# First modulation of a two-block transformer kernel: fp32 products straight from the landed weights, in four column groups

### What does this kernel compute?

```python
def _rmsnorm(x, w):
    return x * rsqrt(mean(x * x, axis=-1, keepdims=True) + EPS) * w
...
# _layer, layer 0
shift, scale, gate = jnp.split(silu(c) @ w_mod + b_mod, 3, axis=-1)       # (2048) @ (2048, 6144)
hx = _rmsnorm(x, norm_w) * (1 + scale[:, None]) + shift[:, None]
mod_c = silu(c_ctx) @ w_mod[:, :n_mod * d] + b_mod[:n_mod * d]
hc = _rmsnorm(ctx, norm_w) * (1 + mod_c[d:2 * d]) + mod_c[:d]
... = _split_in(hx @ w_in)                                                 # and hc @ w_in
```

### Which lines change?

The first modulation leaves the common stream of pieces. Its weights land in a ring of eight slots (`mod_raw`, in the memory that `w_hi` and `w_lo` take later) and are multiplied as they are, fp32 by fp32, without a split. The stationary operand is 32 columns wide (two useful), and the row block decides in which of four groups of 32 columns of the array, and so in which 32 partitions of the PSUM bank, a product is summed. A product with a matrix of group sums adds the four groups and turns the rows into columns at once. The squares of `xT` are added by VectorE, and two products with ones are left where there were sixteen. The orders of ScalarE and VectorE in this stage are written out anew.

```diff
-    ("mod0", 8, 8, 1024), ("in0_conv", 7, 8, 1024), ("in0_ret", 8, 8, 1024),
+    ("in0_conv", 7, 8, 1024), ("in0_ret", 8, 8, 1024),
...
+RING = 8
+GROUPS = 4
+A_AFTER = {18: 0, 24: 1, 30: 2, 38: 3, 46: 4, 54: 5, 60: 6, 63: 7}
 TURN_AT = {8 * i + 10: i for i in range(7)}
-A_AFTER = {20: 0, 28: 1, 36: 2, 44: 3, 52: 4, 60: 5}
 BANK_AFTER = {24 + 8 * j + 2 * t: (j, t) for j in range(5) for t in range(4)}
...
+        mod_raw = sb(modulation, "mod_raw", [P, RING, 1024])
+        modulation.close()
         w_hi = sb(top, "w_hi", [P, SLOTS, 1024], F32R)
...
# SyncE
+            for q in range(LAST):
+                if q >= RING:
+                    sp.wait_ge(s["mod_eaten"], q - RING + 1)
+                sp.dma_start(mod_raw[:, q % RING, :], a["w_mod0"][q, :, :]).then_inc(mod_in[q % RING], 16)
+                if q in A_AFTER:
+                    j = A_AFTER[q]
+                    if j > 1:
+                        sp.wait_ge(s["a_lo_split"], j - 1)
+                    sp.dma_start(a_raw[:, j % 2, :], a["w_first"][j, :, :]).then_inc(a_in[j % 2], 16)
...
# ScalarE: one straight order in place of a loop with a split per piece
+            A(cvec[:, 0:2 * KT], msb[:, 0:2 * KT], ACT.Silu).then_inc(s["c_done"], 1)
+            for h in range(8):
+                first_squares(h)
+            act.wait_ge(s["c_done"], 1)
+            mod_copy(0)
+            act.wait_ge(s["loads_c"], 32)
+            act.wait_ge(s["norm_sum"], 1)
+            A(zflat, aux[2][:, :], ACT.Sqrt, bias=col("eps"), scale=1.0 / D).then_inc(s["norm_root"], 1)
+            mod_copy(1)
+            a_split(0)
+            for half in range(2):
+                first_affine(0, half)
+                first_high(0, half)
...
             def mod_copy(i):
-                act.wait_ge(eaten, 8 * i + 8)
+                act.wait_ge(s["mod_eaten"], 8 * i + 8)
...
-                A(msb[0:4, :], aux[i % 2][0:4, :], ACT.Copy).then_inc(s["md_c"], 1)
+                A(msb[:], aux[i % 2][:, :], ACT.Copy).then_inc(s["md_c"], 1)
...
# VectorE
+            V.tensor_reduce(out=group_sum, in_=mat("ident").rearrange("p (g n) -> p n g", g=GROUPS)[:, 0:2, :], axis=AX.X, op=ALU.add).then_inc(s["sel_done"], 1)
+            for h in range(1, 8):
+                dve.wait_ge(s["sq_done"], h + 1)
+                if h > 1:
+                    dve.wait_ge(s["sq_used"], h - 1)
+                V.tensor_tensor(out=squared[0], in0=squared[0], in1=squared[square_of[h]], op=ALU.add).then_inc(s["sq_used"] if h < 7 else s["sq_total"], 1)
...
# TensorE
             for q in range(LAST):
-                for h in SUM_AT.get(q, ()):
-                    first_sum(h)
+                if q == 8:
+                    pe.wait_ge(s["sq_total"], 1)
+                    for j in range(2):
+                        ins = mm(aux[2][:, :], mat("ones"), squared[0][:, j * 512:(j + 1) * 512], start=(j == 0), stop=(j == 1))
+                    ins.then_inc(s["norm_sum"], 1)
...
-                pe.wait_ge(lo_split, q + 1)
+                pe.wait_ge(mod_in[q % RING], 16 * (q // RING) + 16)
                 for j in range(2):
                     kt = 2 * k + j
-                    for w_part in (w_hi, w_lo):
-                        ins = mm(aux[i % 2][:, :], c_parts[:, 4 * kt:4 * kt + P], w_part[:, q % SLOTS, j * 512:(j + 1) * 512],
-                                 start=(kt == 0 and w_part is w_hi), stop=(kt == KT - 1 and w_part is w_lo))
-                ins.then_inc(eaten, 1)
+                    g0 = 32 * (kt % GROUPS)
+                    ins = mm(aux[i % 2][g0:g0 + 32, :], cvec[:, 2 * kt:2 * kt + 32], mod_raw[:, q % RING, j * 512:(j + 1) * 512],
+                             start=(kt < GROUPS), stop=(kt >= KT - GROUPS), tile_position=(0, g0))
+                ins.then_inc(s["mod_eaten"], 1)
```

More of the change, by code:

```diff
@@ L50 @@
 LAST = 64
-SQUARE_AT = {1: [0], 2: [1, 2], 3: [3, 4], 4: [5], 5: [6], 6: [7]}
-SUM_AT = {4: [0], 5: [1], 6: [2, 3], 7: [4, 5], 8: [6, 7]}
-COPY_AT = {8 * i + 8: i for i in range(8)}
+RING = 8
+GROUPS = 4
+A_AFTER = {18: 0, 24: 1, 30: 2, 38: 3, 46: 4, 54: 5, 60: 6, 63: 7}
 TURN_AT = {8 * i + 10: i for i in range(7)}
[L55 to L60, removed]
-A_AFTER = {20: 0, 28: 1, 36: 2, 44: 3, 52: 4, 60: 5}
 BANK_AFTER = {24 + 8 * j + 2 * t: (j, t) for j in range(5) for t in range(4)}
@@ L186, in build @@
         raw = sb(top, "raw", [P, SLOTS, 1024])
+        modulation = ExitStack()
+        mod_raw = sb(modulation, "mod_raw", [P, RING, 1024])
+        modulation.close()
         w_hi = sb(top, "w_hi", [P, SLOTS, 1024], F32R)
@@ L213, in build @@
         cvec = sb(layer, "cvec", [P, 2 * KT + P])
-        c_parts = sb(layer, "c_parts", [P, 4 * KT + P], F32R)
+        group_sum = sb(layer, "group_sum", [P, 4 * KT + P])[:, 0:2]
         modT = sb(layer, "modT", [P, 2, 32])
@@ L303, in sem @@
             return S[name]
+        mod_in = [sem(f"mod_in{i}") for i in range(RING)]
         raw_in = [sem(f"raw_in{i}") for i in range(SLOTS)]
@@ L313, in build @@
         for n in ("side_col half_a half_d side_used side_sum side_T loads_c loads_p loads_f act_chain dve_chain pool_chain "
-                  "consts lgx lgd cx cz csplit a_hi_split a_lo_split a_eaten sq_done sq_used x_scaled md_c md_T md_d mg_s mg_d mg_w mg_in mg1_in norm_sum norm_root norm_rstd xs_a xs_d tmp_a tmp_d "
+                  "consts lgx lgd cx cz c_done sel_done mod_eaten sq_total a_hi_split a_lo_split a_eaten sq_done sq_used x_scaled md_c md_T md_d mg_s mg_d mg_w mg_in mg1_in norm_sum norm_root norm_rstd xs_a xs_d tmp_a tmp_d "
                   "wide_in xT_ready h_hi_ready h_ready cv_y cv_q cv_done cf_s cf_q cf_r y_scaled "
@@ L339, in build @@
             done_a[name], done_d[name] = na, nd
-            evacuated = {"mod0": 0, "in0_conv": 8, "proj": 0}.get(name, c)
+            evacuated = {"in0_conv": 8, "proj": 0}.get(name, c)
             nd += evacuated
@@ L398, in build @@
                    scores[:, 0:1024], scores[:, 1536:2560]]
+        square_of = [0] + [1 + h % 3 for h in range(7)]
         zflat = scores[:, 1024:1536]
@@ L484, in fetch @@
                     sp.dma_start(raw[:, slot, 0:w], a["w_" + name][SLOTS * group + slot, :, :]).then_inc(raw_in[slot], 16)
[L485 to L490, removed]
                 def fetch_side(piece, side_slot, first=False):
@@ L515, in _ @@
                 looped = 11 if name == "in0_ret" else groups
[L516 to L519, removed]
+                if groups > 1:
                     with sp.Fori(begun, looped) as i:
@@ L678, in first_squares @@
                     act.wait_ge(s["sq_used"], h - 3)
-                A(squared[h % 4], X[:, h * 1024:(h + 1) * 1024], ACT.Square).then_inc(s["sq_done"], 1)
+                A(squared[square_of[h]], X[:, h * 1024:(h + 1) * 1024], ACT.Square).then_inc(s["sq_done"], 1)
             def a_split(j):
@@ L963, in mod_copy @@
             def mod_copy(i):
-                act.wait_ge(eaten, 8 * i + 8)
-                if i == 0:
-                    act.wait_ge(s["csplit"], 2)
-                else:
+                act.wait_ge(s["mod_eaten"], 8 * i + 8)
+                if i > 0:
                     act.wait_ge(s["md_T"], i)
-                A(msb[0:4, :], aux[i % 2][0:4, :], ACT.Copy).then_inc(s["md_c"], 1)
+                A(msb[:], aux[i % 2][:, :], ACT.Copy).then_inc(s["md_c"], 1)
             act.sem_inc(free_a, 1)
@@ new lines, in _ @@
+            for h in range(8):
[10 more added lines that the diff above has]
+                first_high(0, half)
+            mod_copy(2)
@@ new lines, in _ @@
+            a_split(1)
+            a_split(2)
+            mod_copy(3)
+            act.wait_ge(s["loads_p"], 16)
+            A(lg[:], lg[:], ACT.Exp).then_inc(s["lgx"], 1)
+            for half in range(2):
+                first_affine(1, half)
+                first_high(1, half)
+            a_split(3)
+            mod_copy(4)
+            a_split(4)
+            mod_copy(5)
+            for half in range(2):
+                first_affine(2, half)
+                first_high(2, half)
+            a_split(5)
@@ L1001, in _ @@
+            mod_copy(6)
+            a_split(6)
             mod_copy(7)
-            a_split(6)
             for half in range(2):
@@ L1005, in _ @@
                 first_high(3, half)
-            split(LAST, 0)
+            split(0, 0)
             a_split(7)
-            for p in (LAST + 1, LAST + 2):
-                split(p, p % SLOTS)
+            for p in (1, 2):
+                split(p, p)
             norm = 0
@@ L1587, in _ @@
             V.memset(cvec[:, 2 * KT:2 * KT + P], 0.0).then_inc(s["cz"], 1)
[L1588 to L1593, removed]
+            dve.wait_ge(s["loads_c"], 32)
+            V.tensor_reduce(out=group_sum, in_=mat("ident").rearrange("p (g n) -> p n g", g=GROUPS)[:, 0:2, :], axis=AX.X, op=ALU.add).then_inc(s["sel_done"], 1)
[4 more added lines that the diff above has]
```

(61 more changed lines are left out.)

### Where does the old version spend its time?

How to read it: one execution, slowest core, us unless ns; L and a number is a source line. 1 busy time by engine, 2 the same in 40 slices (tenths; PEclk the granted TensorE clock), 3 DMA queues, 4 the chain that set the end, 5 groups by cost and what they waited for, 6 DMA issues and landing times.

```text
span 2914.5 us, 41064 instructions
## 1 busy us (share of the span) xinstructions
PE 2865.1 (98%) x14517; PEld 2452.7 (84%) x14517; DVE 1806.0 (62%) x2333; ACT 1349.2 (46%) x1897; POOL 120.5 (4%) x130
## 2 busy tenths in 40 slices
PE   7999999999999999999999999999999999999999
PEld 4678888888888889998888899998888888888887
DVE  5878888878775346654446666665645554544465
ACT  6732222343443235434445567665544444434464
POOL 0000000010110000001111100000000000000000
PEclk9999999999999999999999999999999999999999
DMA  7855555445564326543334655556555555566655
GB/s 277 298 212 187 188 192 182 163 155 171 182 209 174 101 95 195 181 151 114 109 109 137 183 169 157 182 166 190 169 189 187 191 189 187 189 202 193 195 179 172
DMA packets 144778, 515.23 MB, mean 177 GB/s; under 512 B 16768, under 2 KB 16824, under 8 KB 142752
## 3 DMA queue, kind: packets, MB, share of 16 engines
q1 hardware_dynamic: 141264, 495.01, 52.2%
q0 software_dynamic: 3408, 18.77, 1.8%
HBM read 511.49 MB, written 2.22 MB: 176 GB/s over the span
## 4 chain that ended last, share of the span: by engine, by line
PE 90%; ACT 3%; DVE 3%; issue 2%; DMA 2%; POOL 0%; SPq 0%; ACTq 0%; DVEq 0%
PE main L1855 66%; PE main L1848 16%; PE aux L1805 2%; DMA raw<-in_w_mod 1%; PE aux L2010 1%; PE aux L2019 1%; ACT w_hi L630 1%; DVE w_lo L1121 1%; PE aux L2133 1%; PE aux L2096 1%; PE main L2115 1%; DVE gates L1187 0%; PE aux L2070 0%; ACT gates L668 0%; PE main L2233 0%
## 5 line engine op out<-in xcount | busy, mean ns | idle before, releaser
L1121 DVE TENSOR_TENSOR w_lo<-raw,w_hi 128x1024 fp32r<-128x1024 f32 (+1 forms) x836 | 1012.0, 1213 | 844.9 <-ACT w_hi L630 834.6
L630 ACT ACTIVATE w_hi<-raw 128x1024 fp32r<-128x1024 f32 (+1 forms) x836 | 859.0, 1031 | 1258.3 <-PE main L1855 938.7
L1855 PE MATMUL main<-w_hi,act_hi 128*128 128x512 f32 (+1 forms) x1408 | 531.1, 377 | 2.9 <-DVE scores L1366 1.5
L1855 PE MATMUL main<-w_hi,act_lo 128*128 128x512 f32 (+1 forms) x1408 | 522.0, 371 | 0.0
L1855 PE MATMUL main<-w_lo,act_hi 128*128 128x512 f32 (+1 forms) x1408 | 521.7, 371 | 0.0
L1855 PE MATMUL main<-w_hi,h_all 128*128 128x512 f32 x1664 | 519.7, 391 | 0.9 <-ACT pp L1089 0.9
L1855 PEld LDWEIGHTS main<-w_hi,h_all 128*128 128x128 f32 x1664 | 312.4, 188 | 65.7 <-DVE h_all L1314 1.3
L1855 PE MATMUL main<-w_hi,quarters 128*128 128x384 f32 (+1 forms) x1280 | 357.4, 351 | 0.0
L1855 PE MATMUL main<-w_lo,h_all 128*128 128x512 f32 x832 | 323.8, 389 | 0.0
L1848 PE MATMUL main<-act_hi,w_hi 128*128 128x256 f32 (+1 forms) x960 | 320.6, 334 | 2.1 <-DVE act_lo L1227 1.3
L1848 PE MATMUL main<-act_lo,w_hi 128*128 128x256 f32 (+1 forms) x960 | 319.2, 333 | 0.0
(11 more groups left out here) (299 smaller groups left out, 2702.9 us busy)
## 6 DMA issues: line engine op xcount, KB each, us to landing
raw<-in_w_ffn_up SPq DMA_DIRECT2D x176, 512.0 KB, 3.4
gates<-in_w_side SPq DMA_DIRECT2D x128, 512.0 KB, 3.6
raw<-in_w_in_ret SPq DMA_DIRECT2D x128, 512.0 KB, 4.2
raw<-in_w_in_conv SPq DMA_DIRECT2D x120, 512.0 KB, 4.1
raw<-in_w_out SPq DMA_DIRECT2D x96, 512.0 KB, 3.5
raw<-in_w_ffn_down SPq DMA_DIRECT2D x88, 512.0 KB, 4.2
raw<-in_w_mod SPq DMA_DIRECT2D x64, 512.0 KB, 4.5
raw<-in_w_sb SPq DMA_DIRECT2D x64, 384.0 KB, 3.2
```

The source lines that it names most:

```text
L630: A(w_hi[:, slot, 0:w], raw[:, slot, 0:w], ACT.Copy).then_inc(hi_split, 1)
L1121: V.tensor_tensor(out=w_lo[:, slot, 0:w], in0=raw[:, slot, 0:w], in1=w_hi[:, slot, 0:w].bitcast(F32), op=ALU.subtract).then_inc(lo_split, 1)
L1855: ins = mm(bank[:, c0:c1], x, w_part[:, slot, j * n + c0:j * n + c1], start=(k == 0 and j == 0 and i == 0), stop=(k == per - 1 and j == 1 ...
```

### How long did it take before?

| | before |
|---|---|
| time, median of 3 | 2915.72 us (2915.59 to 2917.03) |
| span of the profiled execution | 2914.5 us |
| PE busy | 2865.1 us (98%) |
| DVE busy | 1806.0 us (62%) |
| ACT busy | 1349.2 us (46%) |
| chain that ended last, by engine | PE 90%, ACT 3%, DVE 3%, issue 2%, DMA 2% |
| w_mod transfers | 64 of 512.0 KB, median 4.5 us from issue to landing |

### What did the forecast say?

Weight supply and hand-overs, not TensorE, were taken to bound the first stage; with splits gone and eight pieces under way, transfer takes 132 us, 18 less than 150, giving 2898 us, range 2888 to 2915.

### Did it help?

Change in run time: -1.2%.

The changed kernel takes 2879.98 us (median of 4, 2879.13 to 2880.48) beside 2915.65 us for the kernel before (median of 4): a ratio of 0.9877, 95% interval 0.9865 to 0.989, or 35.7 us less.

A forecast was written before the change was run, and what follows sets the result against it.

The forecast's parts named there:

- the weight supply and the hand-overs: First stage of the kernel before: claimed to be the bound in place of TensorE, with the last product ending at 149.96 us.
- the term for the transfer: Weight transfer in the first stage: 127.5 us at full use, 132 us at a share of 0.97, 18 us less than 150.
- The price of a piece on TensorE: Modulation products of one piece: about 0.86 us with overlap, 1.72 us without, against 0.93 us for the four present products.
- its condition: Modulation products on TensorE: each column group's second pass runs beside the next group's first, giving about 0.86 us a piece.
- The losing branch: Modulation products run one after another: stage about 158 us, 8 us later, kernel 2924 us; slower by over 0.2% given 12%.
- some 20 us of start, sums and turns: First stage in the losing case: time added to 64 pieces at 1.72 us and 20 bank steps at 1.38 us.

### Why was the prediction right in direction and half the size?

**The forecast was 2898 us; 2879.98 us were measured.** The main cause of the gain: the first stage now takes its weights at 401 GB/s between 20 and 100 us in place of 269, because eight landing slots without splits keep the DMA engines supplied (6.9 transfers under way on average in these 80 us, counted from issue to landing, in place of 2.5), and because four fp32 products side by side in four column groups (0.99 us, against 3.43 us one after another over the whole array) let TensorE keep up. The last product of the modulation ended at 113.45 us, not at 149.96.

**What bounds the stage: right for the kernel before, half so for the changed one.** The forecast named the weight supply and the hand-overs, not TensorE, and held that whatever moves the last product moves the end almost one to one. Last product 36.5 us earlier, end 35.7 us earlier; the dense part behind it took 2746.6 us before and 2746.8 us after. It also held that what remains after the change is the transfer. That fits up to some 50 us; from there on TensorE has no break, and it ends its last product 5.8 us after the last piece has landed (at 107.6 us).

**The step that failed is the term for the transfer.** It took the stage's 291 GB/s at a DMA busy share of 0.85 as 127.5 us at full use, which makes 342 GB/s, and put 132 us on the stage at a share of 0.97 (the division gives 131.4). The last piece landed at 107.6 us in place of 146.4, and the last product ended at 113.45. The busy share is no measure of the rate that is left: between 60 and 100 us the changed kernel's DMA engines moved 403 GB/s at a share of 1.02, 395 GB/s per unit of share, where before they moved 297 at 0.88, 338 per unit. The kernel before had shown that more is to be had, in its first 20 us and in the rates of 3.75 us slices from 0 to 150 us:

```profile
0.00:20.00 20.00, 9.31 (x18) 5.65 (x19) 5.88 (x7) 8.81 (x11) 4.61 (x12) 1.00 0.90 357
```

```profile
GB/s 105 405 417 421 418 370 352 238 231 276 202 143 144 159 259 332 360 230 212 339 297 269 318 347 320 334 213 251 347 291 292 277 333 374 215 224 359 246 304 404
```

With the load of the input beside the weights the first 20 us reached 357 GB/s, and four slices in them 405 to 421 GB/s, above the 342 taken as the ceiling; the forecast left that unused. The Trainium skill, "HBM Reference", Specifications (TRN2), says that a core streaming alone reaches about 425 GB/s, well over its share with its neighbour running; the 401 GB/s here agree far better with that than with the 342 of the forecast.

**The price of a piece on TensorE was also too high, and its condition mattered.** The forecast put 0.86 us on a piece with overlap and said that this stays under the transfer. A piece costs 0.50 us in pairs (0.99 for two) and 0.98 us alone, 0.62 us on average. Against the transfer as it turned out, the forecast's price would not have been hidden: an estimate from these rows is that the 40 pieces behind 50.33 us at 0.86 in place of 0.62 us would end the stage some 10 us later. With an order of groups in which a pair takes 1.85 us and a lone piece 1.83 us, 1.15 us on average, TensorE is full from 40 us on and the kernel takes 2903.1 us: there the stage is bound by TensorE, not the transfer. The Trainium skill, "TensorE: Matmul & The Clock Gate", Part 3, says that products in different column groups run concurrently; the trace agrees, 0.99 against 3.43 us for four products.

**The losing branch was real.** The forecast's strongest way to lose, products one after another, was put at 2924 us; with the groups taken out and all else kept, the kernel took 2927.8 us, a piece 1.72 us as priced. Its some 20 us of start, sums and turns came to 25.5 us (163.21 - 64 x 1.72 - 20 x 1.38). Only the chance of it had to be judged blind, as the kernel before has no products in column groups.

**How the gain divides.** Eight slots in the kernel before, splits kept, took 2906.5 us: 8.8 us, then VectorE's splits are the chain. The whole change with four slots took 2900.6 us: 15.5 us less than the kernel before on the same chip. Together they give 35.7 us, some 11 more than the sum, since more slots only help when nothing else limits how fast they are emptied, and faster emptying only when enough are under way. The sums' move to VectorE is 3 to 5 us of it: with the sixteen products with ones back on TensorE the kernel took 2884.5 us. The new orders of ScalarE and VectorE and the new times of the `w_in` fetches were not run by themselves; what they are worth stays open.

**What the gain left behind.** From 50 us to the last product TensorE was busy for 62.68 of 63 us and the DMA engines at a share of 1.01, so both limits are now close together. One cost is new: a bank step between pieces takes 1.59 us with column groups and 1.38 or 1.39 us without, some 4 us over the 20 steps (20 x 0.2).

### What carries over to other kernels?

A rate divided by its busy share gives no ceiling for a transfer (342 GB/s here, where 401 were reached): look for the highest rate of any stretch of the same trace, and ask how many pieces were under way there. When few columns of the stationary operand are used, column groups can make plain fp32 products as cheap as split ones (0.50 to 0.98 us a piece here, against 0.93), and free the two engines that did the splitting; deal neighbouring products out to different groups, since the order alone was worth 23 us here. Depth and emptying rate of a ring belong together: try both before judging one.

### What did the runs show of the hardware?

Products in different column groups overlap beyond the next one in the program: with two products in group one followed by two in group two, all four took 1.85 us, as long as two (1.83 us). The records show it: the weight loads stand four at once and then two and two, 0.45 and 0.43 us apart, and the eight records of the four products (two each) start in pairs, some 13 ns from one another, at 63.22, 63.67, 64.10 and 64.53 us. Four records have started by 63.69 us, where the first product has but two; so the second group began before the second product of the first.

The DMA engines' busy share went along with very different rates. Between 60 and 100 us it was 338 GB/s per unit of share in the kernel before (297 at 0.88; four slots, splits), 350 with four slots and no splits (308 at 0.88) and 395 with eight and none (403 at 1.02), but 313 with eight slots and no splits where the groups were taken out and TensorE emptied the slots slowly (247 at 0.79). So neither the splits nor the slots explain it alone. What goes along with it in these four kernels is the mean number of transfers under way, counted from issue to landing in the same 40 us: 2.6, 3.0, 6.1 and 2.2 in this order. Why a packet counts as busy for longer when fewer are under way stays open.
